# Reordering a two-layer hybrid encoder kernel: state-space masks, first attention chunks, the last mLSTM output and one table store

## The chip, the cores and the metric

The kernel runs on 1 core of one Trainium2 chip. The metric is the device time of one execution in microseconds; before the change it is 2489.29 us, the median of 3 runs (2488.05 to 2492.05).

## What is computed

Two sequences (256 and 1024 tokens, width 1024) go through two layers with shared code. Each layer is, from the reference, cut to what matters:

```python
h = rmsnorm(x)
aq, ak, av, sz, sxbc, sdt, mq, mk, mv, mo, mi, mf = split(h @ w_in)
ya = window_attention(aq, ak, av)      # 4 heads, 2 key heads, keys of the chunk and its two neighbours, relative bias, sink
yb = ssd_mixer(sz, sxbc, sdt)          # y = scan forwards + scan backwards + xs * d_skip; rmsnorm(y * silu(z))
yc = mlstm_mixer(mq, mk, mv, mo, mi, mf)   # sigmoid(o) * rmsnorm per head(h_f + h_b), h = num / den
x = x + concat([ya, yb, yc]) @ w_out
x = x + expert_choice_ffn(rmsnorm(x))  # 16 experts, each takes its top tokens
```

In the scans a chunk of 128 tokens multiplies C Bᵀ by exp(cs[t] - cs[s]), kept on one side of the diagonal. All is float32.

## The kernel before

The 1280 tokens are NC = 10 chunks of 128 (chunks 0 and 1 the short sequence). Every engine's program is written out by hand, one after the other, and the engines meet at counting semaphores: `link` issues an instruction, raises a semaphore and waits for it, `wait_ge` waits for another engine's. So the order of the work is the order of the lines for each engine, and what stands behind a wait waits too. TensorE is PE, VectorE DVE, ScalarE ACT, GpSimd POOL, SyncE SP (it issues most DMAs).

The projections h @ w_in are cut into units (`unit(u)`, L1599), written in turn to the PSUM banks `ps[:, 0]` and `ps[:, 1]`; `evac(u)` on ACT copies a unit out, and unit u+2 waits for that. A layer then has these stages:

- **State-space stage** (`ssd_*`). SP loads for each chunk the cumulative sums, repeated over all partitions, into `SCR` (`cs_load`, L544, two buffers; the load of chunk c waits for the sums of chunk c-2, `y_made`). POOL masks both directions (`ssd_mask`, L643, called `SCR L648` in the profile), DVE subtracts (`ssd_exponents`, L1205), ACT exponentiates (`ssd_exp`, L904), POOL adds the directions (`ssd_both`, L651), DVE multiplies by C Bᵀ (`ssd_weights`, L1210), PE sums (`ssd_products`, `ssd_sum`, L1733 to L1753). POOL's skip product xs * d_skip (L664, into `TMP`) waits for the gated output of the chunk before (`y_gated`), since DVE's `ssd_output` (L1217) uses `TMP`. PE fills the time with three units a chunk; these are units of 512 and 256 columns in chunks 0 to 3 and of 256 columns in chunks 4 to 9. In layer 0, SP also stores a table of relative biases to DRAM ahead of the first load (L560) and reads it back, repeated, after the load of chunk 2.
- **mLSTM stage** (`ml_*`). Per chunk: a load, POOL's masks, eight exponentials on ACT, DVE's `ml_weights`, PE's `ml_sum`, DVE's `ml_read` (frees the PSUM banks that the next `ml_sum` needs), `ml_output` (division, sum of directions, squares for the norm) and `ml_gate`. PE does the last projection units (those of the attention) in between. For the first attention chunks DVE also makes the squares (`attn_square`, L1305, one of 128x384 and one sum) and POOL the norms (`attn_root`, `attn_norm`).
- **First attention chunks** (L1943 to L1974 on PE). Chunks go in `ORDER` (2 to 9, then 0 and 1). Per chunk: `turn_qk` (transposes), `keep_turned` (DVE), `scores(n, j)`, `attn_shift` (DVE), `attn_exps` (ACT, L953), `attn_den` (DVE), `attn_scale` (POOL, L703, called `SCR L708`), `turn_p` (PE, L1851), `keep_p` (ACT, L961, called `MID L967`), and the products with the values in `turn_y(n, 2)`. `turn_y(n, 0)` and `(n, 1)` turn the outputs of the two scans, `keep_y` copies each, `out_proj` is the product with w_out and `add_x` adds x.
- **Passes** n = 1 to 7 (L1975), then two tails: in each, `out_proj(n)` in pieces with the attention of chunks n+1 and n+2, the second norm and the router of chunk n-1 between them.
- **Experts**, whose weights are streamed from DRAM.

## Time and profile before

| | |
|---|---|
| median of 3 runs | 2489.29 us (2488.05 to 2492.05) |
| profiled execution, own time | 2489.63 us |
| its span, first to last instruction | 2487.8 us |
| mean granted TensorE clock | 0.977 |
| busy: PE, DVE, ACT, POOL | 95%, 42%, 23%, 21% of the span |
| PE idle in the state-space, mLSTM, first attention stage of layer 0 | 6.6, 4.0, 7.7 us |

Layer 0 has its state-space stage from 234 to 410 us, mLSTM to 546, the first attention chunks to 600, the passes to 760, the experts to 1240; layer 1 has the same order 1238.4 us later. In the profile's rows a bracket tells how long the engine stood idle before the instruction, and what ended that; "L1568 ps<-X,Y" is a matmul that writes PSUM. One `mm` of float32 is two rows, a transpose one. The granted clock is the share of 2.4 GHz that TensorE was given.

### The profile page before, as it was taken

The page shows a single profiled execution, that of the slowest core. Times are in us where ns is not written, and L with a number is a line of the kernel's source. Part 1 is how long each engine was busy: PE and PEld are TensorE (multiplying, and loading weights), DVE is VectorE, ACT ScalarE, POOL GpSimd, SP SyncE. Part 2 cuts the span into 40 slices and gives each one's busy share as a digit, 9 for nine tenths or more (in the row PEclk, how much of TensorE's full clock was granted, in tenths as well). Part 3 has the DMA queues.
Part 4 walks back from the last instruction along what each step waited for, and adds up shares of the span by engine and source line. Part 5 has one row for each costly group of instructions (what it writes and reads, how often), then busy time and mean ns, then how long its engine had stood idle before and what let it go on. Part 6 is the DMA issues. An engine that isn't in the chain of part 4 may idle for free.

```text
span 2487.8 us, 33972 instructions
## 1 busy us (share of the span) xinstructions
PE 2374.0 (95%) x13534; PEld 1707.6 (69%) x13534; DVE 1036.6 (42%) x2009; ACT 566.3 (23%) x1223; POOL 528.3 (21%) x544
## 2 busy tenths in 40 slices
PE   7999999998998999999889999999999989999997
PEld 4577587874555878887655765878655457888785
DVE  4852445586546111111148424545865561111110
ACT  3220232333331111111032212323433311111110
POOL 1011443134211111111110224432332101211110
PEclk9999999999998999999999999999999989999998
DMA  3102231121227788878421022312212278887882
GB/s 127 37 18 68 81 102 52 60 94 52 77 77 279 243 288 288 282 249 289 101 101 37 17 68 68 105 48 69 85 56 72 85 270 270 292 285 256 279 287 49
DMA packets 149342, 352.22 MB, mean 142 GB/s; under 512 B 9885, under 2 KB 38049, under 8 KB 149186
## 3 DMA queue, kind: packets, MB, share of 16 engines
q1 hardware_dynamic: 134210, 308.11, 34.7%
q0 software_dynamic: 14976, 41.95, 6.8%
q8 instruction: 108, 1.77, 0.3%
q14 instruction: 48, 0.39, 0.1%
HBM read 307.75 MB, written 42.28 MB: 141 GB/s over the span
## 4 chain that ended last, share of the span: by engine, by line
PE 79%; DVE 11%; POOL 3%; ACT 2%; DMA 2%; issue 2%; SPq 0%; POOLq 0%; DVEq 0%; ACTq 0%; PEldq 0%
PE ps L1568 74%; DVE SCR L1040 2%; DVE TMP L1040 2%; POOL SCR L648 1%; PE ps L2091 1%; POOL SCR L653 1%; PE ps L1857 1%; ACT SCR L939 1%; DVE MID L1164 1%; PE ps L1917 1%; DMA SCR<-cs_rows 1%; PE ps L1584 1%; DVE MID L1040 1%; ACT SCR L906 1%; DMA SCR<-m_rows 1%
## 5 line engine op out<-in xcount | busy, mean ns | idle before, releaser
L1568 PE MATMUL ps<-MID,HT 128*128 128x512 f32 (+1 forms) x2176 | 600.5, 497 | 4.3 <-PE ps L1568 3.1
L1568 PE MATMUL ps<-HT,MID 128*128 128x160 f32 (+1 forms) x4192 | 577.5, 304 | 6.4 <-DVE HT L1040 3.4
L1568 PEld LDWEIGHTS ps<-HT,MID 128*128 128x128 f32 (+1 forms) x4192 | 563.6, 188 | 26.2 <-issue 26.0
L1568 PE MATMUL ps<-RING,HT 128*128 128x256 f32 (+2 forms) x2080 | 478.2, 398 | 6.0 <-ACT MID L828 3.5
L1568 PEld LDWEIGHTS ps<-RING,HT 128*128 128x128 f32 (+1 forms) x2080 | 379.7, 194 | 96.1 <-issue 43.2
L1568 PEld LDWEIGHTS ps<-MID,HT 128*128 128x128 f32 (+1 forms) x2176 | 229.1, 152 | 225.9 <-issue 206.0
L1568 PE MATMUL ps<-HT,RING 128*128 128x512 f32 (+1 forms) x960 | 353.9, 526 | 3.0 <-ACT MID L822 3.0
L1049 DVE SCALAR_TENSOR_TENSOR HT<-HT,ps 128x160 f32<-128x160 f32 x128 | 41.1, 321 | 708.2 <-ACT HT L1017 696.0
L1568 PEld LDWEIGHTS ps<-HT,RING 128*128 128x128 f32 x960 | 181.0, 191 | 164.0 <-issue 156.3
L772 POOL DMA_INDIRECT y_prompt<-SCR,idxp x32 | 50.6, 1582 | 675.3 <-ACT SCR L1027 654.1
L1017 ACT ACTIVATE HT<-ps 128x160 f32<-128x160 f32 x128 | 38.9, 304 | 571.3 <-PE ps L1568 560.4
L1040 DVE TENSOR_TENSOR HT<-ps,part 128x512 f32<-128x512 f32 (+1 forms) x180 | 113.7, 632 | 71.5 <-PE ps L1584 24.6
L639 POOL TENSOR_TENSOR SCR<-MID,small 128x512 f32<-128x512 f32 x32 | 40.2, 1257 | 332.8 <-ACT MID L842 268.0
L1040 DVE TENSOR_TENSOR SCR<-SCR,ps 128x512 f32<-128x512 f32 x80 | 55.0, 687 | 129.3 <-POOL SCR L653 96.2
L1568 PE MATMUL ps<-MID 128*64 128x128 f32 (+3 forms) x1136 | 101.2, 312 | 4.3 <-DVE RING L1044 2.3
L1040 DVE TENSOR_TENSOR SCR<-SCR,small 128x1024 f32<-128x1024 f32 (+1 forms) x60 | 58.4, 973 | 95.6 <-POOL SCR L648 94.9
L1568 PEld LDWEIGHTS ps<-MID 64*128 64x128 f32 (+1 forms) x1136 | 75.8, 175 | 28.7 <-issue 18.5
L1022 ACT ACTIVATE SCR<-ps,small 128x512 f32<-128x512 f32 x64 | 44.0, 688 | 214.3 <-PE ps L1568 214.3
L1568 PE MATMUL ps<-MID,SCR 128*128 128x65 f32 (+1 forms) x640 | 79.7, 278 | 9.4 <-DVE TMP L1040 9.2
L708 POOL TENSOR_TENSOR SCR<-SCR,small 128x1536 f32<-128x1536 f32 (+1 forms) x20 | 48.1, 2406 | 178.6 <-DVE small L1340 178.4
L1568 PEld LDWEIGHTS ps<-MID,SCR 128*128 128x128 f32 x640 | 74.8, 192 | 14.6 <-issue 11.5
L1040 DVE TENSOR_TENSOR TMP<-MID,small 128x256 f32<-128x256 f32 (+1 forms) x64 | 27.1, 424 | 132.0 <-PE ps L1568 130.9
(215 smaller groups left out, 2141.6 us busy)
## 6 DMA issues: line engine op xcount, KB each, us to landing
MID<-w_gate SPq DMA_DIRECT2D x32, 2048.0 KB
MID<-w_up SPq DMA_DIRECT2D x32, 2048.0 KB
MID<-w_down SPq DMA_DIRECT2D x32, 2048.0 KB, 15.1
RING<-w_in SPq DMA_DIRECT2D x22, 1024.0 KB, 5.3
SCR<-cs_rows SPq DMA_DIRECT2D x20, 1024.0 KB, 5.1
SCR<-m_rows SPq DMA_DIRECT2D x20, 512.0 KB, 4.0
MID<-w_out SPq DMA_DIRECT2D x8, 1024.0 KB, 6.7
y_sample<-RING SPq DMA_DIRECT2D x16, 512.0 KB, 2.6
```

Of the source, the lines that this page charges most:

```text
L639: link(pool.tensor_tensor(DXS[:, n % 2, d, :].rearrange("p (h e) -> p h e", h=SH), XS[:, c, :].rearrange("p (h e) -> p h e", h=SH), WS[:, ...
L648: link(pool.affine_select(out=v, in_=v, compare_op=ALU.is_ge, fill=NEG, base=0, pattern=[[0, SH], [sgn, P]], channel_multiplier=-sgn), d_m ...
L653: link(pool.tensor_tensor(DM[:, c % 2, 0, :], DM[:, c % 2, 0, :], DM[:, c % 2, 1, :], ALU.add), d_summed)
L708: link(pool.tensor_tensor(v, v, ADEN[n % 2].unsqueeze(2).to_broadcast([P, AH, nk * P]), ALU.mult), pn_made)
L772: pool.indirect_dma_start(yp4, bass.IndirectOffsetOnAxis(ap=idxp[:, e:e + 1], axis=0), YOP[e % 2], None, compute_op=ALU.add, bounds_check= ...
L906: link(act.activation(DM[:, c % 2, d, :], DM[:, c % 2, d, :], ACT.Exp), d_exp)
L939: link(act.activation(v, v, ACT.Exp, bias=U[:, c, d, h:h + 1], scale=-1.0), md_exp if h == MH - 1 else act_chain)
L1017: link(act.activation(THG, ps[:, 2 + f % 2, 0:TOK], ACT.Tanh, scale=0.5), gate_tanh)
L1022: link(act.mul(YO[e % 2][:, hf * 512:(hf + 1) * 512], ps[:, 4 + hf, :], gts[:, e:e + 1]), down_scaled)
L1040: link(dve.tensor_tensor(out, a, b, op), to)
L1049: link(dve.scalar_tensor_tensor(out=out, in0=a, scalar=x, in1=b, op0=op0, op1=op1), to)
L1568: return pe.matmul(out, a, b, start=start, stop=stop)
```

## The change

Six things are moved; nothing is computed otherwise. (1) SP stores the table behind the loads of chunks 0 and 1 instead of ahead of them, and reads it back after the load of chunk 4. (2) POOL makes the masks of chunk c+1 ahead of its wait for `y_gated` and of the skip product of chunk c. (3) ACT copies unit U_QK ahead of the first exponentials, and unit U_ATT-2 ahead of the scaling of the last output. (4) DVE makes half an attention square in each of the mLSTM chunks 1 to 8 instead of a whole one in chunks 1 to 4, and POOL's roots and norms follow. (5) In the first attention chunks ACT copies the turned probabilities of the first chunk (`keep_p(0)`) ahead of the exponentials of the second; on PE `out_proj(0, 1, 6, 8)` and `turn_qk(4)` stand ahead of the turns of the second chunk; DVE and POOL are reordered to fit. (6) The last mLSTM output (`ml_output(9)`) goes to the end of pass 2, its gate to that of pass 3, a memset to that of pass 4; POOL's root for it stands in pass 3. So that both can be under way, the second norm uses column 4 of `ssb` and `rsb`.

POOL at the start of the state-space stage; L648 is the pair of masks, L653 the sum of both directions, L664 (L667 after) the skip product, L616 and L617 the root. Before:

```order
L648 AFFINE_SELECT SCR<-SCR 128x1024 x2
L653 TENSOR_TENSOR SCR<-SCR 128x1024
L664 TENSOR_TENSOR TMP<-MID,part 128x512
L648 AFFINE_SELECT SCR<-SCR 128x1024 x2
L653 TENSOR_TENSOR SCR<-SCR 128x1024
L664 TENSOR_TENSOR TMP<-MID,part 128x512
L648 AFFINE_SELECT SCR<-SCR 128x1024 x2
L616 TENSOR_SCALAR small<-small 128x1
L617 TENSOR_TENSOR small<-small 128x1
```

And now, in the same place:

```order
L648 AFFINE_SELECT SCR<-SCR 128x1024 x2
L653 TENSOR_TENSOR SCR<-SCR 128x1024
L648 AFFINE_SELECT SCR<-SCR 128x1024 x2
L667 TENSOR_TENSOR TMP<-MID,part 128x512
L653 TENSOR_TENSOR SCR<-SCR 128x1024
L648 AFFINE_SELECT SCR<-SCR 128x1024 x2
L667 TENSOR_TENSOR TMP<-MID,part 128x512
L616 TENSOR_SCALAR small<-small 128x1
L617 TENSOR_TENSOR small<-small 128x1
```

The masks of the next chunk have changed places with the skip product, and with the wait ahead of it.

PE in the first attention chunks, from the turns of the first chunk's probabilities (L1857 is `turn_p`, L1835 `turn_qk`, L1869 and L1874 `turn_y` 0 and 1, MID,HT a piece of `out_proj`). Before:

```order
L1857 MATMUL ps<-cstt,SCR 128x128 x8
L1568 MATMUL ps<-RING,HT 128x384 x2
L1568 MATMUL ps<-MID 64x128 x8
L1568 MATMUL ps<-RING,HT 128x384 x2
L1869 MATMUL ps<-cstt,MID 128x128 x4
L1568 MATMUL ps<-MID,HT 128x512 x2
L1857 MATMUL ps<-cstt,SCR 128x128 x6
L1568 MATMUL ps<-MID,HT 128x512 x2
L1874 MATMUL ps<-cstt,MID 128x128 x2
L1857 MATMUL ps<-cstt,SCR 128x128 x6
L1835 MATMUL ps<-cstt,RING 128x128 x3
L1568 MATMUL ps<-MID 64x128 x12
```

Now, with the lines of the changed file:

```order
L1877 MATMUL ps<-cstt,SCR 128x128 x8
L1588 MATMUL ps<-RING,HT 128x384 x2
L1588 MATMUL ps<-MID 64x128 x8
L1588 MATMUL ps<-RING,HT 128x384 x2
L1889 MATMUL ps<-cstt,MID 128x128 x4
L1588 MATMUL ps<-MID,HT 128x512 x4
L1855 MATMUL ps<-cstt,RING 128x128 x3
L1877 MATMUL ps<-cstt,SCR 128x128 x6
L1896 MATMUL ps<-cstt,MID 128x128 x2
L1877 MATMUL ps<-cstt,SCR 128x128 x6
L1588 MATMUL ps<-MID,HT 128x512
L1588 MATMUL ps<-MID 64x128 x12
```

Both pieces of the projection and the turn of chunk 4's keys now stand ahead of the second chunk's turns.

ACT in the same stage (L958 and L959, after L965 and L966, are `attn_exps`; L967, after L974, is `keep_p`). Before:

```order
L958 ACTIVATE SCR,small<-SCR,small 128x256 x4
L959 ACTIVATE small<-small 128x4
L958 ACTIVATE SCR,small<-SCR,small 128x384 x4
L959 ACTIVATE small<-small 128x4
L967 COPY MID<-ps 128x256 x4
L967 COPY MID<-ps 128x384 x4
```

Now:

```order
L965 ACTIVATE SCR,small<-SCR,small 128x256 x4
L966 ACTIVATE small<-small 128x4
L974 COPY MID<-ps 128x256 x4
L965 ACTIVATE SCR,small<-SCR,small 128x384 x4
L966 ACTIVATE small<-small 128x4
L974 COPY MID<-ps 128x384 x4
```

The first chunk's four copies have moved ahead of the second chunk's exponentials.

The diff, cut to its core:

```diff
                     sp.wait_ge(state_made, len(STEPS))
-                    if layer == 0:
-                        sp.wait_ge(state_kept, len(STEPS))
-                        sp.dma_start(btab[:, 0:NREL], table).then_inc(table_stored, 16)
                     for c in range(NC):
                         cs_load(c)
-                        if layer == 0 and c == 2:
+                        if layer == 0 and c == 1:
+                            sp.wait_ge(state_kept, len(STEPS))
+                            sp.dma_start(btab[:, 0:NREL], table).then_inc(table_stored, 16)
+                        if layer == 0 and c == 4:
...
                     for c in range(NC + 1):
+                        if c + 1 < NC:
+                            ssd_mask(c + 1, 0)
+                            ssd_mask(c + 1, 1)
                         if c < NC:
                             if c >= 1:
                                 pool.wait_ge(y_gated, c)
...
-                        if c + 1 < NC:
-                            ssd_mask(c + 1, 0)
-                            ssd_mask(c + 1, 1)
...
                             attn_scale(0)
                             attn_root(4)
                             attn_norm(4)
-                        if c >= 1:
+                            attn_scale(1)
+                            attn_root(5)
+                            attn_norm(5)
+                        if 1 <= c < NC:
                             pool.wait_ge(h_summed, c)
                             rroot(rsb, ssb, MH, 4.0 / HD, 4 * EPS, h_rooted)
-                        if 1 <= c <= 4:
-                            attn_root(c - 1)
-                        if c in (3, 4):
-                            attn_norm(c - 3)
-
-                    attn_scale(1)
+                        if c in (2, 4, 6, 8):
+                            attn_root(c // 2 - 1)
+                        if c in (3, 5):
+                            attn_norm(c // 2 - 1)
...
+                        if n == 3:
+                            pool.wait_ge(h_summed, NC)
+                            rroot(rsb, ssb, MH, 4.0 / HD, 4 * EPS, h_rooted)
...
                     evac(U_QK - 1)
+                    evac(U_QK)
                     ssd_exp(0, 0)
                     ssd_exp(0, 1)
                     for c in range(NC + 1):
-                        if c < NC:
+                        if 1 <= c < NC:
                             evac(U_QK + 3 * c)
...
+                        if c == NC:
+                            evac(U_ATT - 2)
...
                     attn_exps(0)
+                    keep_p(0)
                     attn_exps(1)
-                    keep_p(0)
...
-                        if 1 <= c <= 4:
-                            attn_square(c - 1)
+                        if 1 <= c <= 8:
+                            if c % 2:
+                                attn_product(c // 2)
+                            else:
+                                attn_sum(c // 2 - 1)
...
                     keep_turned(2)
+                    keep_y(0, 1)
                     ml_gate(NC - 2)
-                    keep_y(0, 1)
                     attn_shift(1, 0)
                     attn_den(0)
                     attn_shift(1, 1)
                     keep_turned(3)
                     attn_square(4)
-                    ml_output(NC - 1)
-                    attn_den(1)
-                    attn_square(5)
                     attn_shift(2, 0)
                     keep_y(0, 2)
-                    ml_gate(NC - 1)
+                    attn_den(1)
                     attn_shift(2, 1)
...
                     keep_y(1, 0)
                     take_x(0)
+                    keep_turned(4)
+                    attn_square(5)
                     keep_y(1, 1)
-                    keep_turned(4)
                     keep_y(1, 2)
+                    add_x(0, 1)
+                    attn_den(2)
                     attn_square(6)
-                    attn_den(2)
-                    link(dve.memset(AFF[0][2 * E:3 * E, SEQS[0]:512], -1.0))
...
                         route(n - 1)
+                        if n == 2:
+                            ml_output(NC - 1)
+                        if n == 3:
+                            ml_gate(NC - 1)
+                        if n == 4:
+                            link(dve.memset(AFF[0][2 * E:3 * E, SEQS[0]:512], -1.0))
...
                     out_proj(0, 0, 6, 8)
+                    out_proj(0, 1, 6, 8)
+                    turn_qk(4)
                     turn_p(1, 0)
                     turn_p(1, 1)
-                    out_proj(0, 1, 6, 8)
                     turn_y(1, 1)
                     turn_p(1, 2)
                     turn_p(1, 3)
-                    turn_qk(4)
+                    out_proj(1, 0, 0, 1)
                     turn_y(1, 2)
```

`attn_product` and `attn_sum` are the two instructions of `attn_square`. `turn_y(1, 1)` now also waits for `a_kept` 5, and `turn_qk(4)` for the fourth instead of the fifth copy of `keep_y`, since they share a PSUM bank in the new order.

## Rows read from the trace of the kernel before

**Rows 1.** The page's first line.
```profile
span 2487.8 us, 33972 instructions
```
**Rows 2.** Stretches; columns: length, busy PE, PEld, DVE, ACT, POOL, PEclk, DMA share, GB/s.
```profile
600.00:760.00 160.00, 158.87 (x787) 81.20 (x786) 87.22 (x188) 54.20 (x135) 28.21 (x35) 1.00 0.24 85
...
494.60:501.40 6.80, 6.80 (x30) 5.67 (x30) 6.39 (x13) 2.52 (x7) 4.06 (x6) 0.50 0.25 77
```
**Rows 3.** Timeline at the stage's start in both layers: start, length, engine, what, [idle before].
```profile
250.30 3.69 PE L1568 MATMUL ps<-HT,RING 128*128 128x256 f32 x16 [1.97 <-ACT MID L822]
...
1488.21 3.69 PE L1568 MATMUL ps<-HT,RING 128*128 128x256 f32 x16 [1.01 <-ACT MID L822]
...
1491.83 0.30 PEld L1568 LDWEIGHTS ps<-MID 64*128 64x128 f32 x4 [0.33 <-DVE SCR L1040]
...
234.37 0.40 SPq L560 DMA_DIRECT2D bias_table<-bias  x1
```
**Rows 4.** TensorE's waits: us, times, longest; 232 to 420, 1470 to 1660, whole kernel.
```profile
PE ps L1568 <- DVE TMP L1040: 3.0, 3, 1.3
PE ps L1568 <- ACT MID L828: 1.5, 2, 1.0
...
PE ps L1568 <- DVE TMP L1040: 2.1, 2, 1.5
PE ps L1568 <- ACT MID L828: 2.0, 3, 1.0
...
PE ps L1568 <- DVE TMP L1040: 9.2, 11, 1.5
```
**Rows 5.** Timeline of GpSimd and VectorE in a short chunk, layer 0.
```profile
376.43 1.05 POOL L664 TENSOR_TENSOR TMP<-MID,part 128x512 f32<-128x512 f32 x1 [6.77 <-DVE MID L1040]
...
392.76 1.04 POOL L664 TENSOR_TENSOR TMP<-MID,part 128x512 f32<-128x512 f32 x1 [6.77 <-DVE MID L1040]
...
378.82 1.23 DVE L1040 TENSOR_TENSOR SCR<-SCR,small 128x1024 f32<-128x1024 f32 x1 [2.54 <-POOL SCR L648]
381.10 1.25 DVE L1040 TENSOR_TENSOR SCR<-SCR,small 128x1024 f32<-128x1024 f32 x1 [1.06 <-POOL SCR L648]
```
**Rows 6.** The stretch of one short chunk, from one row load's issue to the next.
```profile
362.15:377.29 15.14, 14.26 (x77) 11.74 (x76) 8.69 (x11) 4.46 (x8) 7.17 (x6) 1.00 0.42 140
```
**Rows 7.** Lines L648 (masks) and L547 (row loads): ns min/median/max; landing.
```profile
L648 POOL TENSOR_SCALAR_AFFINE_SELECT SCR<-SCR x40: 1093/1618/2139, 243.4 to 1633.4; 128x1024 f32<-128x1024 f32 x40
...
DMA to landing us min/median/max: 5.0/5.1/10.4
```
**Rows 8.** Timeline of TensorE and VectorE in mLSTM chunks 2 and 3, layer 0.
```profile
487.50 3.72 PE L1568 MATMUL ps<-RING,HT 128*128 128x256 f32 x16
...
492.94 2.15 PE L1568 MATMUL ps<-MID,SCR 128*128 128x65 f32 x16 [0.84 <-DVE TMP L1040]
...
496.92 5.92 PE L1568 MATMUL ps<-RING,HT 128*128 128x256 f32 x16
...
488.74 0.56 DVE L1040 TENSOR_TENSOR TMP<-MID 128x384 f32<-128x384 f32 x1
```
**Rows 9.** Timeline of the first attention chunks, layer 0, four engines.
```profile
565.89 1.06 PE L1857 MATMUL ps<-cstt,SCR 128*128 128x128 f32 x4 [3.64 <-ACT MID L967]
...
585.53 0.55 PE L1857 MATMUL ps<-cstt,SCR 128*128 128x128 f32 x3 [0.67 <-POOL SCR L708]
...
562.17 0.62 ACT L958 ACTIVATE SCR<-SCR,small 128x384 f32<-128x384 f32 x1 [4.95 <-DVE small L1040]
...
582.73 2.75 POOL L708 TENSOR_TENSOR SCR<-SCR,small 128x1536 f32<-128x1536 f32 x1 [7.96 <-DVE small L1340]
...
564.25 0.17 DVE L1049 SCALAR_TENSOR_TENSOR small<-TMP 128x8 f32<-128x8 f32 x1
...
567.44 0.16 DVE L1040 TENSOR_TENSOR small<-small 128x4 f32<-128x4 f32 x1
```
**Rows 10.** Timeline of VectorE in a pass, layer 0.
```profile
632.92 0.69 DVE L1397 COPY HT<-ps 128x512 f32<-128x512 f32 x1 [2.95 <-PE ps L1917]
```

More of the change, by code:

```diff
@@ L1309, in attn_square, with attn_sum @@
                         tt(SQ, qk, qk, ALU.mult)
+                    def attn_sum(n):
                         link(dve.tensor_reduce(out=QKS[:, n, :], in_=heads(SQ, 6), axis=AX, op=ALU.add), a_squared)
+                    def attn_square(n):
+                        attn_product(n)
+                        attn_sum(n)
                     def keep_turned(n):
```

23 lines of the change are left out of this document (13 added, 10 removed).

## The prediction

> **What bounds the kernel now.** I read the page first, then the busy time of each engine by stage, then the waits of TensorE, then the timelines around each wait. The execution profiled took 2489.63 us, its span is 2487.8 us [rows 1], and the median of the runs is 2489.29, so I work from 2489.6 and take 0.3 off at the end. TensorE is busy in 95% of the span. In the output passes it is as good as full: 158.87 of 160 us [rows 2]. So work taken off another engine pays only where TensorE stands still, and the change touches four such places, in each of the two layers. A second price hangs on the first: a stretch in which the granted clock is 0.50 (1.2 instead of 2.4 GHz), as from 494.6 to 501.4 [rows 2]. The reader should see there that TensorE counts as full and yet does half the work. Each stretch of this kind in the four places came within 3 us of an idle spell of 0.7 us or more.
>
> **Start of the state-space stage.** TensorE stands 1.97 us in layer 0 and 1.01 in layer 1 until ScalarE evacuates a PSUM bank (L822) [rows 3]. That bank had been full for about 7 us (it takes as long to fill one bank of 512 columns); the copy is queued behind the two exponentials of chunk 0, which wait for the row loads. Moved ahead, the copy finds ScalarE idle, so the whole wait goes. What is late next is the product of the weights of chunk 0: in layer 1 the next TensorE step, ssd_products(1) at 1491.83, already waits 0.33 us for VectorE [rows 3]. The chain to that product is not shortened in layer 1, so only about 0.3 us of the 1.01 is kept. In layer 0 the chain starts earlier too, since the store of the table (0.40 us to issue, rows 3) no longer stands ahead of the first row load; layer 0 becomes like layer 1 and keeps about 1.2. The table's load, moved two chunks later, is wanted only 200 us on. **Gain 1.5 us.**
>
> **Short chunks of the state-space stage.** Chunks 4 to 9 have shorter projections. TensorE's idle before L1568 there is 3.0 + 1.5 us in layer 0 and 2.1 + 2.0 in layer 1, released by VectorE's output and by ScalarE's copy L828 [rows 4]. The cycle behind it is read on GpSimd: from one skip product (376.43) to the next (392.76) are 16.33 us [rows 5], while a chunk gives TensorE 14.26 us of work in a stretch of 15.14 [rows 6]. The other engines so fall back 2.1 us a chunk, use up TensorE's lead of some 6 to 7 us in three chunks, and from 374 on TensorE waits for them. In the changed order the masks of chunk c+1 stand ahead of GpSimd's wait for the gated output of chunk c-1. Their rows were requested at the end of the sum of chunk c-1 and take 5.1 us in the median to land [rows 7], so the masks are done while VectorE still makes the output. VectorE can then go from the output straight to both exponents. What falls out of the cycle is the stretch from 376.43 to 378.82 (skip product and first mask, 2.4 us) and VectorE's wait of 1.06 for the second mask [rows 5]: 16.3 - 2.4 - 1.1 = 12.8 us, under TensorE's 14.3. The skip product is now about 9 us later than the load's request, and it is wanted only when the next chunk's sum is made, some 14 us after it. So the idle goes: 4.5 + 4.1 = 8.6 us, less 0.1 for the end of the stage, where the last copy still stands behind the scaling of the last output. **Gain 8.5 us.**
>
> The bound on this: masks and VectorE can hold each other up. A mask takes 1.093 us alone and up to 2.139 when an exponent runs beside it [rows 7]. Now the masks fall on the output instead. If each of the two costs the cycle its extra 1.05 us, it is 14.9 us; TensorE's lead of 6 to 7 us over six chunks forgives about 1 us a chunk, so nothing is lost until 15.3. The Trainium skill (GPSIMD Engine Reference, Specifications) says that GpSimd's SBUF interfaces are shared with VectorE, with contention when a VectorE instruction has two SBUF inputs. By that rule this change moves the masks from two such instructions onto the four in the output; the trace's 1.093 against 2.139 agrees with the rule. The first rival is what this would do at its worst.
>
> **mLSTM loop.** Half of each attention square (0.56 us, rows 8) moves from chunks 1 to 4 into 5 to 8, and half of the normalising on GpSimd with it. At 492.94 TensorE waits 0.84 us for VectorE's read of the chunk before, which had a whole square, 0.56 + 0.55, ahead of it [rows 8]. With half of it gone the wait falls by 0.6; the same in layer 1. In layer 1 two more waits (0.14 and 0.84, at chunks 5 and 6) come from masks queued behind this normalising, which is gone from there: 1.0. In chunks 5 to 8 VectorE waits for exponentials anyway, which hides the half squares. Bounds: 0, and 4.1 us, since of the 9.2 that TensorE waits for these reads in the whole kernel 5.1 lie in the stage before [rows 4]. **Gain 2.2 us.**
>
> **First attention chunks.** TensorE stands 3.64 us at 565.89 [rows 9], since ScalarE exponentiates the second chunk first (from 562.17) and copies the first chunk's turned probabilities after it. Now the copies come first and run at TensorE's pace, and about 0.3 us of the wait is left. The second chunk's exponentials start 1.2 us later, near 563.4, and end near 566.6. The last mLSTM output stood on VectorE between them and the denominator (564.25 to 567.44, rows 9); it is now in a later pass, so the denominator and the scaling on GpSimd still come 1.9 us earlier, near 567.0. The key turn of chunk 4 and the projection that were behind the first turns are ahead of them and fill the time. I carry this on in the new order: first turn of the second chunk near 571, its copies done near 574.3, exponentials of the third chunk to 577.3, denominator to 577.8, scaling (2.75 us, rows 9) to 580.6. So pass 1 reaches turn_p(2,0) near 580.8 instead of 585.53 [rows 9], and **its wait of 0.67 us grows to about 1.9**: that scaling is late next. The gain is 4.7 us, of which 1.7 is the slow clock that followed the 3.64; I count the other 3.0, for two layers **6.0 us**. Bounds: 1 us a layer if VectorE and GpSimd hold each other up on the way, 4.7 if the clock stays whole.
>
> **The passes.** The last output (2.7 us), its gate (0.9), the memset (0.3) and GpSimd's root (1.2) move to the ends of passes 2 to 4. VectorE stands 2.95 us before 632.92 [rows 10], in each pass of this kind, waiting for TensorE; work that makes it 2.2 us late at the head of pass 3 is caught up there. Cost nothing; without that cover, some 2 us a layer.
>
> **The clock.** Where the idle goes, I expect the slow stretch behind it to go too. Its price is read at both levels: sixteen rows of 128x256 take 5.92 us at 496.92, against 3.72 at 487.50 [rows 8]; a slow stretch costs nearly half its length. Behind the waits of the short chunks lie 3.4 + 3.4 us in layer 0 and 6.8 in layer 1: cost 6.0. Behind the waits of mLSTM chunk 3 lie 6.8 and 3.4: cost 4.8. **I count these 10.8 us.** I leave out 3.3 (layer 1, mLSTM chunk 6), 1.6 (layer 0, chunk 7, whose wait is for a load) and 3.3 (attention), where a wait stays or may.
>
> **Sum:** 1.5 + 8.5 + 2.2 + 6.0 = 18.2 us of idle, and 10.8 of clock, 29.0. 2489.6 - 29.0 - 0.3 = **2460.3 us**.
>
> **Rivals.**
> (a) Masks and output hold each other up so far that the cycle stays near 16.3 us. For: both engines touch the same memory at once, up to 2.139 against 1.093 us. Against: it would take 3.5 us a chunk, above the 2.1 that the masks lost before. The 8.5 us and their 6.0 of clock fall out: 2474.8. Chance 0.12.
> (b) The clock falls as often as before, since the stretches of small matmuls stay. For: short waits (0.3 to 0.5 us) remain, and new ones come. Against: no slow stretch in the long chunks, which have the same small matmuls and no idle. 2489.3 - 18.2 = 2471.1. Chance 0.18.
> (c) Slower. GpSimd's masks wait for the row load, and the skip product, the root and the sum of exponentials are queued behind that wait. From a landing to VectorE's reads for the output are 12.8 us, and TensorE asks for those reads 26 us after the request (a whole short chunk and the projections of the next). If a load lands over 13 us after its request, each chunk is late by the rest, in some 16 chunks. At 16 us that is 48 us lost, against 14.5 of the other gains: 2489.3 + 48 - 14.5 = 2523. The median is 5.1 and the longest of twenty 10.4 [rows 7], so 0.02.
> (d) The change does not do what it says in the attention part: the scaling of the third chunk is later than I have it and the passes start as before: 2460.3 + 6 = 2466.3. Chance 0.08.
>
> **Numbers.** Forecast 0.60, rivals as given. The low end takes the 6.6 us of clock that I left out and 2 of the bounds: 2451. The high end reaches (b) and (a), 2475. A measurement of this kernel can tell about 0.2% from no change, 5 us. Faster by more than that: all but (c) and a mix of (a) with (b) and (d), 0.95; the same 0.03; slower 0.02.
>
> **What would show it.** The wait for L822's bank is gone and ssd_products(1) waits some 0.6 us for VectorE; no wait of TensorE on VectorE's TMP or L828 in the short chunks, and skip products no longer 16.3 us apart but at TensorE's pace, near 14.3; 0.25 us instead of 0.84 at mLSTM chunk 3; no 3.6 us wait at the third turn of the first chunk, but one of 1 to 2.5 us at the first turn of the third; passes as full as before. I am wrong if the short chunks still show those waits, or if the clock is at 0.50 for as long as before in the same places.

## The result and the profile after

The changed kernel takes 2461.28 us in the median of four runs (2457.20 to 2464.66), against 2489.32 for the kernel before: a ratio of 0.9885, 95% interval 0.9868 to 0.9903. The prediction was 2460.3. The profiled execution took 2460.58 us. First its page and its stretches. The columns are those of [rows 2]; the boundaries are, in each layer, TensorE's first `turn_keys` (start of the mLSTM work), its first `turn_y`, the middle of its second turn of the third attention chunk (1.35 us behind the start of the first turn, in both kernels), and the last `turn_y(n, 0)`. In layer 0 of the kernel before these are 419.6, 541.9, 586.9 and 736.6 us, where the section on the time before has the rounder 410, 546, 600 and 760.

```profile
span 2458.7 us, 33972 instructions
```
```profile
0.00:413.70 413.70, 395.67 (x1785) 273.10 (x1785) 228.31 (x310) 112.91 (x195) 111.52 (x112) 0.99 0.21 68
413.70:533.45 119.75, 116.23 (x849) 98.82 (x849) 77.91 (x169) 42.95 (x108) 31.59 (x48) 0.99 0.21 71
533.45:574.40 40.95, 36.24 (x194) 19.81 (x195) 32.69 (x64) 14.42 (x40) 17.05 (x21) 1.00 0.24 91
574.40:724.08 149.68, 148.57 (x776) 77.25 (x774) 77.42 (x156) 55.66 (x140) 32.92 (x38) 1.00 0.22 79
724.08:1637.55 913.47, 877.05 (x4954) 652.84 (x4952) 345.68 (x617) 169.06 (x325) 183.26 (x164) 0.98 0.49 166
1637.55:1755.54 117.99, 114.56 (x849) 97.61 (x849) 76.57 (x167) 42.95 (x108) 31.79 (x48) 1.00 0.21 72
1755.54:1796.50 40.96, 36.25 (x195) 19.82 (x196) 33.87 (x66) 14.44 (x40) 17.11 (x22) 1.00 0.24 91
```

The same stretches of the kernel before, cut at the same instructions:

```profile
0.00:419.56 419.56, 395.92 (x1784) 271.83 (x1785) 212.88 (x312) 113.05 (x195) 109.61 (x112) 0.99 0.20 67
419.56:541.87 122.31, 119.35 (x849) 101.20 (x849) 77.61 (x166) 43.28 (x109) 32.34 (x48) 0.96 0.21 70
541.87:586.88 45.01, 37.51 (x194) 20.79 (x195) 36.19 (x73) 14.13 (x40) 18.25 (x23) 0.96 0.21 82
736.60:1657.52 920.92, 881.39 (x4954) 655.31 (x4952) 330.53 (x619) 169.25 (x325) 181.79 (x164) 0.98 0.49 165
```

Layer 1 has 122.56 us for the mLSTM loop and 45.24 for the first attention chunks. So the 29.1 us between the spans lie in three places. Both sides are one execution each: that of before has a mean granted clock of 0.977, as low as any of the 40 runs of before for which it is known (median 0.981), so that what these differences say of the clock is an upper end.

| place | predicted, both layers | by the stretches, layer 0 + layer 1 |
|---|---|---|
| up to the first `turn_keys` (start and short chunks) | 1.5 + 8.5 + 6.0 = 16.0 | 5.9 + 7.4 = 13.3 |
| mLSTM loop | 2.2 + 4.8 = 7.0 | 2.6 + 4.6 = 7.2 |
| first attention chunks | 6.0 | 4.1 + 4.3 = 8.4 |
| passes | 0 | 149.68 in both kernels |

**Short chunks.** GpSimd and VectorE in a short chunk of layer 0, which answers [rows 5]:

```profile
368.94 2.58 POOL L648 TENSOR_SCALAR_AFFINE_SELECT SCR<-SCR 128x1024 f32<-128x1024 f32 x2 [2.83 <-DMA SCR<-cs_rows]
373.67 2.01 POOL L667 TENSOR_TENSOR TMP<-MID,part 128x512 f32<-128x512 f32 x1 [2.14 <-DVE MID L1047]
...
388.17 2.02 POOL L667 TENSOR_TENSOR TMP<-MID,part 128x512 f32<-128x512 f32 x1 [2.15 <-DVE MID L1047]
```
```profile
368.42 0.69 DVE L1047 TENSOR_TENSOR TMP<-ps,small 128x512 f32<-128x512 f32 x1
369.14 1.44 DVE L1047 TENSOR_TENSOR TMP<-TMP 128x512 f32<-128x512 f32 x1
370.61 0.69 DVE L1047 TENSOR_TENSOR TMP<-ps,small 128x512 f32<-128x512 f32 x1
...
373.56 3.21 DVE L1047 TENSOR_TENSOR SCR<-SCR,small 128x1024 f32<-128x1024 f32 x2
```

The masks (L648) now wait for the row load and for nothing else, and both stand ahead of the output. The skip products (L667) are 14.5 us apart instead of 16.3. VectorE goes from the output straight into both exponents (`x2`). And the two engines do hold each other up: 1.44 us for the output's operation `TMP<-TMP` beside a mask, which takes 0.69 in the kernel before; 2.01 instead of 1.05 for the skip product beside the exponents. The operation that reads PSUM keeps its 0.69 beside the masks (370.61). The lines as wholes, answering [rows 7]:

```profile
L648 POOL TENSOR_SCALAR_AFFINE_SELECT SCR<-SCR x40: 1091/1349/2136, 242.1 to 1608.5; 128x1024 f32<-128x1024 f32 x40
...
L667 POOL TENSOR_TENSOR TMP<-MID,part x20: 1045/2012/2015, 253.0 to 1625.5; 128x512 f32<-128x512 f32 x20
...
DMA to landing us min/median/max: 5.1/5.4/10.1
```

**TensorE's waits**, answering [rows 3, 4, 8, 9]: first of the whole kernel (us, times, longest), then single ones on the timeline.

```profile
PE ps L1588 <- DVE TMP L1047: 5.3, 13, 0.8
...
PE ps L1877 <- POOL SCR L708: 3.7, 2, 1.9
```
```profile
252.04 0.49 PE L1588 MATMUL ps<-MID 64*128 64x128 f32 x4 [0.94 <-DVE SCR L1047]
...
413.70 0.63 PE L1798 MATMUL ps<-cstt,MID 128*128 128x128 f32 x4 [1.20 <-ACT MID L833]
...
479.29 1.97 PE L1588 MATMUL ps<-MID,SCR 128*128 128x65 f32 x16 [0.84 <-DVE TMP L1047]
...
486.76 1.97 PE L1588 MATMUL ps<-MID,SCR 128*128 128x65 f32 x16 [0.17 <-DVE TMP L1047]
...
553.79 0.82 PE L1877 MATMUL ps<-cstt,SCR 128*128 128x128 f32 x4 [0.39 <-ACT MID L974]
...
573.05 0.55 PE L1877 MATMUL ps<-cstt,SCR 128*128 128x128 f32 x3 [1.86 <-POOL SCR L708]
```

The wait for L822's bank is gone, and `ssd_products(1)` waits 0.94 us (0.87 in layer 1). The waits for VectorE's reads fell from 9.2 to 5.3 us and none is left in the short chunks. The third turn of the first attention chunk waits 0.39 instead of 3.64, the first turn of the third 1.86 instead of 0.67. In the mLSTM loop the wait at sum 3 fell from 0.84 to 0.17 us (486.76), but the one at sum 2 rose to 0.84 (479.29); in the kernel before it is:

```profile
484.56 1.97 PE L1568 MATMUL ps<-MID,SCR 128*128 128x65 f32 x16 [0.51 <-DVE TMP L1040]
```

**The clock.** In the four places of the change (start of the stage, short chunks, mLSTM loop, first attention chunks) only two stretches at 0.50 are left, both in layer 0: 6.8 us from 254.0 and 3.4 us from 520.3. Before there were nine, 40.9 us long in all.

### The profile page after: what moved, and what is told of

It is laid out like the page before. It is cut to its first block, busy times and chain, and to the rows that moved or that the text cites. A ratio compares the mean times of both kernels' runs of the same rounds, so it can differ in the third digit from the quotient of the medians.

```text
span 2458.7 us, 33972 instructions
## 1 busy us (share of the span) xinstructions
PE 2358.7 (96%) x13534; PEld 1698.8 (69%) x13534; DVE 1068.0 (43%) x2009; ACT 565.4 (23%) x1223; POOL 529.8 (22%) x544
## 4 chain that ended last, share of the span: by engine, by line
PE 85%; DVE 9%; ACT 2%; DMA 2%; issue 1%; POOL 1%; SPq 0%; DVEq 0%; POOLq 0%; ACTq 0%; PEldq 0%
PE ps L1588 79%; DVE SCR L1047 2%; PE ps L2115 1%; DVE TMP L1047 1%; PE ps L1877 1%; DVE MID L1171 1%; PE ps L1939 1%; ACT SCR L946 1%; DMA SCR<-cs_rows 1%; PE ps L1604 1%; DMA SCR<-m_rows 1%; DVE SCR L1056 1%; DVE HT L1047 0%; ACT SCR L965 0%; PE ps L1798 0%
## 5 line engine op out<-in xcount | busy, mean ns | idle before, releaser
L1588 PE MATMUL ps<-RING,HT 128*128 128x256 f32 (+2 forms) x2080 | 466.8, 391 | 2.5 <-DVE RING L1051 1.3
L1588 PEld LDWEIGHTS ps<-RING,HT 128*128 128x128 f32 (+1 forms) x2080 | 372.7, 190 | 86.1 <-issue 37.1
L1047 DVE TENSOR_TENSOR SCR<-SCR,small 128x1024 f32<-128x1024 f32 (+1 forms) x60 | 77.4, 1291 | 34.8 <-POOL SCR L648 32.8
L616 POOL TENSOR_SCALAR small<-small 128x1 f32<-128x1 f32 (+1 forms) x80 | 31.3, 391 | 251.8 <-ACT HT L999 136.6
```

Source lines behind the costliest of these rows:

```text
L616: link(pool.tensor_scalar(out[:, 0:n], src[:, 0:n], mul, eps, ALU.mult, ALU.add))
L1047: link(dve.tensor_tensor(out, a, b, op), to)
L1588: return pe.matmul(out, a, b, start=start, stop=stop)
```

## The experiments

My theory was the prediction's: other engines made TensorE wait, the clock fell behind those waits, and both prices were paid. The rivals: the clock follows the small matmuls and not the idle; the parts of the change need each other; the half squares do nothing, since the profile after shows VectorE full in mLSTM chunks 3 to 8 and TensorE as idle in that loop as before (3.5 and 3.4 us against 3.0 and 3.1). The kernels ran in three groups (a, b, c), each with runs of before on the same chip, whose medians are 2484.59, 2486.43 and 2486.82 us.

### Parts alone

**a1_masks**, before with one edit:

```diff
                     for c in range(NC + 1):
+                        if c + 1 < NC:
+                            ssd_mask(c + 1, 0)
+                            ssd_mask(c + 1, 1)
                         if c < NC:
...
-                        if c + 1 < NC:
-                            ssd_mask(c + 1, 0)
-                            ssd_mask(c + 1, 1)
```

> Before with the masks of chunk c+1 moved ahead of GpSimd's wait for the gated output, and nothing else of the change. Theory of the prediction: the waits of the short chunks go (8.5 us) and the slow clock behind them too (6.0 us): 14.5 us faster. Rival, the clock follows the small matmuls and not the idle: 8.5 us faster, and stretches at 0.50 as long as before in chunks 4 to 9. Rival, masks and VectorE hold each other up: no change, skip products 16.3 us apart.

Measured: 2472.88 us, ratio 0.9950 (0.9937 to 0.9964), so 12 us faster. From the sum of chunk 6 to the first `turn_keys`, in before, then in a1_masks (both layers each):

```profile
359.09:419.56 60.47, 55.09 (x282) 45.64 (x281) 32.40 (x46) 20.95 (x38) 27.36 (x24) 0.94 0.16 53
1597.00:1657.52 60.52, 54.93 (x283) 45.82 (x281) 32.24 (x46) 20.95 (x38) 27.35 (x24) 0.94 0.16 53
```
```profile
359.27:412.90 53.63, 51.72 (x283) 43.96 (x281) 33.88 (x43) 19.69 (x36) 24.23 (x22) 1.00 0.18 61
1589.65:1643.30 53.65, 51.74 (x283) 43.99 (x282) 33.68 (x43) 19.74 (x36) 24.80 (x22) 1.00 0.19 60
```

6.8 and 6.9 us less, 13.7 together, near the 14.5 predicted for idle and clock. By the rows, 7.1 of it is idle (length less busy) and 6.6 is busy time. The masks do it alone. The whole kernel gained 2 us less than the stretch.

**a2_attn** is the change without the masks, the copies moved ahead, the table and the half squares (the hunks of the first attention chunks and the passes). Its core, on ScalarE, VectorE and TensorE:

```diff
                     attn_exps(0)
-                    attn_exps(1)
                     keep_p(0)
+                    attn_exps(1)
...
-                    ml_output(NC - 1)
...
+                        if n == 2:
+                            ml_output(NC - 1)
...
                     out_proj(0, 0, 6, 8)
+                    out_proj(0, 1, 6, 8)
+                    turn_qk(4)
                     turn_p(1, 0)
                     turn_p(1, 1)
-                    out_proj(0, 1, 6, 8)
```

> Before with the new order of the first attention chunks and the last mLSTM output in the passes, whole squares and all else as before. Theory of the prediction: 3.0 us of idle in each of two layers, and the slow clock behind the wait of 3.64 us (3.3 us in both layers) which the prediction left out: 6.0 to 9.3 us faster. Rival, the passes start as late as before: 0. Rival, the last output makes the passes late: 4 us less than that.

Measured: 2474.14 us, ratio 0.9954 (0.9940 to 0.9968), about 11 us faster (10.5 by the medians). From the first `turn_y` to the third chunk it takes 41.9 and 41.0 us against 45.0 and 45.2, the passes 150.4 and 149.7; in layer 0 a slow stretch of 3.4 us lies across the boundary between the two and makes them 1.7 longer in sum. The order does what it says without the other parts.

**a4_half**, before with

```diff
-                        if 1 <= c <= 4:
-                            attn_square(c - 1)
+                        if 1 <= c <= 8:
+                            if c % 2:
+                                attn_product(c // 2)
+                            else:
+                                attn_sum(c // 2 - 1)
```

and GpSimd's roots and norms spread as in the change.

> Before with each attention square split in two halves in the mLSTM loop (chunks 1 to 8 instead of 1 to 4), with GpSimd's part spread the same way, nothing else. Theory of the prediction: 2.2 us of idle less and 4.8 us of slow clock less: 7 us faster. Rival, read from the profile of the changed kernel: VectorE is full in chunks 3 to 8, so each half square shows as a wait of 0.4 us, the idle is the same, and only the clock may gain: 0 to 4.8 us faster.

Measured: 2480.24 us, ratio 0.9982 (0.9973 to 0.9991), 4.5 us faster. The mLSTM loop in both layers:

```profile
419.03:536.90 117.87, 114.57 (x849) 97.51 (x849) 76.32 (x164) 42.95 (x108) 31.61 (x48) 1.00 0.21 72
1651.75:1769.58 117.83, 114.56 (x848) 97.51 (x849) 76.78 (x165) 42.95 (x108) 31.50 (x48) 1.00 0.21 72
```

The loop is 4.4 and 4.7 us shorter, more than either side expected of it. TensorE's idle (length less busy) is 3.3 in both, about as in before (3.0 and 3.1), and its busy time is 4.8 and 4.9 less, by the clock. The whole kernel's gain fits the second theory and the loop's own the first; which of the two terms it is, the fillings below tell. A part of the gap between 4.5 and 9.1 is the pair of executions: a4_half's profile is the fastest of its eleven runs (2476.99), that of before (2489.63) is above every run beside the group.

**b1_masks_back** is the changed kernel with the reverse of a1_masks' edit.

> The changed kernel with the masks put back behind the skip product, all else of the change kept. From a1_masks, which was 11.7 us faster than before: 11.7 us slower than the changed kernel. If the parts of the change overlap (the clock of one part pays for another), less than 8; if they need each other, more than 15. TensorE's waits for VectorE's output and for ScalarE's copies come back in chunks 7 to 9 (4 to 4.5 us of idle in each layer).

Measured: 2471.55 us, ratio 0.9944 (0.9930 to 0.9957). The changed kernel's ratio is 0.9885, so the masks are worth about 15 us there (0.0059 x 2486), some 6 us either way by the two intervals. TensorE's waits of 0.55, 1.24 and 1.15 us ahead of sums 7 to 9 are back in layer 0, and the stretch from sum 6 takes 62.2 and 59.9 us. So the parts add as far as these runs can tell: 12 + 11 + 4.5 for the three alone, 28 for the change. The table store and the copies moved ahead have no run of their own.

### Filling the waits

If the clock falls behind idle spells, it should stay up when TensorE has something to do in them. `keep_clock(bank, n)` of the kernel makes n matmuls of 128x384 whose result nobody reads.

**a3_fill**, before with

```diff
+                        if c >= 7:
+                            pe.wait_ge(proj_read, U_QK + 3 * c + 2)
+                            keep_clock((U_QK + 3 * c + 3) % 2, 1 if c == 7 else 2)
                         ssd_sum(c)
...
+                        if (layer, c) in ((0, 3), (1, 3), (1, 6)):
+                            pe.wait_ge(proj_read, U_ATT + NC + c)
+                            keep_clock((U_ATT + NC + c + 1) % 2, 1)
                         ml_sum(c)
...
                     for h in range(AH):
+                        if h == 2:
+                            pe.wait_ge(a_kept, 3)
+                            keep_clock(3, 5)
                         turn_p(0, h)
```

> Before, with nothing moved: in the waits of the state-space sums 7, 8 and 9, of mLSTM sum 3 (and 6 in layer 1) and of the third turn of the first attention chunk, TensorE makes matmuls of 128x384 into a free bank (1, 2, 2, 1 and 5 of them, estimated at 0.64 us each), whose result nobody reads. The idle is as long as before, but filled. If the clock falls because of idle spells: the slow stretches behind these waits go (392, 409, 494.6, 566, 1631, 1733, 1757; 34 us long in all), so up to 17 us faster, less about 1 us where fillers are longer than the wait. Rival, the clock falls because of the small matmuls: 0 to 2 us slower.

Measured: 2497.92 us, ratio 1.0049 (1.0036 to 1.0063), slower. The short chunks show a fault of mine:

```profile
378.74 1.65 PE L1568 MATMUL ps<-cstt 128*128 128x384 f32 x2 [4.52 <-ACT MID L828]
```

The bank that I took is free only when a copy queued on ScalarE is done, so the filling itself waited 4.5 us; that stage says nothing. The two others are a fair test, since nothing waited there. The mLSTM loop of both layers, with the first attention chunks of layer 0 between them:

```profile
425.91:545.28 119.37, 115.47 (x850) 97.80 (x851) 76.88 (x165) 42.95 (x108) 32.10 (x48) 1.00 0.21 71
545.28:590.57 45.29, 39.35 (x205) 21.66 (x205) 37.73 (x76) 14.42 (x40) 18.68 (x23) 1.00 0.21 82
1667.91:1787.70 119.79, 116.35 (x853) 98.10 (x853) 76.78 (x166) 42.96 (x108) 31.95 (x48) 1.00 0.20 71
```

One or two matmuls in the loop and five ahead of the third turn keep the clock at 1.00 in both. The loop is 2.9 and 2.8 us shorter for it, of 10.2 us of slow clock in each layer. The attention stretch is not shorter at all: 45.3 against 45.0. TensorE's waits took the time back: the one for the scores of the third chunk is 1.56 us long here (at 573.55) and 0.32 in before.

**c3_fill** mends the fault: the same, but in the state-space stage with bank 2, which nobody uses there, so without a wait.

```diff
+                        if c == 8:
+                            keep_clock(2, 1)
                         for u in range(U_QK + 3 * c, U_QK + 3 * c + 3):
                             unit(u)
                         if c + 1 < NC:
                             ssd_products(c + 1)
+                        if c >= 7:
+                            keep_clock(2, 1 if c == 7 else 2)
                         ssd_sum(c)
```

> a3_fill with its fault mended: in the state-space stage the filling matmuls of 128x384 go into bank 2, which nobody reads there, so they wait for no copy. They stand ahead of sums 7, 8 and 9 (1, 2, 2) and of the first projection of chunk 8 (1); mLSTM sums 3 (and 6 in layer 1) and the third turn of the attention as in a3_fill (1, and 5). Nothing is moved against before. If the slow clock is set off by idle spells: no stretch at 0.50 in chunks 7 to 9, in the mLSTM loop and in the first attention chunks (34 us in before), and 8 to 15 us faster than before (the mLSTM part was 119.4 us long in a3_fill against 122.3; the attention part was 45.3 with and without slow clock, so it gives nothing). Rival, it comes with the small matmuls: slow stretches in chunks 7 to 9 as before, and 0 to 5 us faster from the mLSTM part alone.

Measured: 2485.91 us, ratio 1.0001 (0.9991 to 1.0010). From sum 6 to the first `turn_keys`:

```profile
359.14:419.20 60.06, 56.14 (x294) 45.79 (x293) 32.25 (x46) 20.93 (x38) 27.32 (x24) 1.00 0.16 53
1598.29:1658.60 60.31, 56.38 (x295) 45.82 (x293) 32.23 (x46) 20.93 (x38) 27.31 (x24) 1.00 0.16 53
```

The clock is at 1.00 throughout, as the theory says, and the time is what it was: 60.1 and 60.3 against 60.5 and 60.5. What set it is seen on GpSimd, whose skip products follow each other as before, whatever TensorE does:

```profile
376.49 1.05 POOL L664 TENSOR_TENSOR TMP<-MID,part 128x512 f32<-128x512 f32 x1 [6.77 <-DVE MID L1040]
...
392.82 1.04 POOL L664 TENSOR_TENSOR TMP<-MID,part 128x512 f32<-128x512 f32 x1 [6.78 <-DVE MID L1040]
```

That is 16.33 us, as in [rows 5]. So in the kernel before the slow clock of this stage cost nothing, and the matmuls put in did not either. The whole kernel says the same: the 11 runs of c3_fill have a mean granted clock of 0.984 to 0.986, the 15 of before beside them 0.979 to 0.984, and the times agree within 0.1%. In the mLSTM loop c3_fill is shorter (121.0 and 119.4 us), in the first attention chunks of layer 0 longer (46.9, with a slow stretch of 3.4 us in another place). My expectation of 8 to 15 us was wrong, by the error of adding its price to that of the idle as if either could be had alone. The table has the other profiles too (length in us, behind it how long the clock was at 0.50):

| kernel, layer | short chunks | mLSTM loop | first attention chunks |
|---|---|---|---|
| before, 0 and 1 | 60.5 (6.8), 60.5 (6.8) | 122.3 (10.2), 122.6 (10.2) | 45.0 (3.4), 45.2 (3.4) |
| c3_fill, 0 and 1 | 60.1 (0), 60.3 (0) | 121.0 (3.4), 119.4 (0) | 46.9 (3.4), 45.0 (0) |
| a2_attn, 0 and 1 | 60.0 (6.8), 60.3 (0) | 120.4 (6.8), 120.9 (3.4) | 41.9 (1.9), 41.0 (0) |
| a4_half, 0 and 1 | 61.8 (6.8), 60.3 (3.4) | 117.9 (0), 117.8 (0) | 45.6 (6.8), 45.4 (6.8) |
| changed kernel, 0 and 1 | 53.2 (0), 53.2 (0) | 119.8 (3.4), 118.0 (0) | 41.0 (0), 41.0 (0) |

With the old order of the masks the stage takes 59.9 to 62.2 us in all profiles but a3_fill's, and some 60 both with 6.8 us of slow clock and with none; with the new order the eight profiles that have it give 52.6 to 53.6, and in none did the clock fall there. In the mLSTM loop slow clock does cost time, but not always the half that one row loses in [rows 8]: 2.9 of 10.2 us in before (against a3_fill), 1.9 of 3.4 in the changed kernel (119.8 against 117.9 in b4_fill), 0.9 of 3.4 in c1_all (117.9 against 117.0 in c2_all_fill). The full half is paid in the passes. In b1_masks_back 3.4 us of slow clock fell there in layer 1 and none in layer 0; from the first turn of the third chunk to the last `turn_y(n, 0)`:

```profile
576.23:727.26 151.03, 149.91 (x779) 78.03 (x780) 78.22 (x157) 56.06 (x140) 33.98 (x41) 1.00 0.22 78
1805.46:1958.19 152.73, 151.61 (x780) 78.90 (x781) 77.90 (x157) 56.06 (x140) 33.98 (x41) 0.99 0.22 78
```

That is 1.70 us for 3.4.

**b4_fill** is the changed kernel with

```diff
+                            if c == 0:
+                                keep_clock(2, 1)
                             ssd_products(c + 1)
...
+                        if (layer, c) in ((0, 2), (0, 7), (1, 4)):
+                            pe.wait_ge(proj_read, U_ATT + NC + c)
+                            keep_clock((U_ATT + NC + c + 1) % 2, 1)
                         ml_sum(c)
```

> The changed kernel with one matmul of 128x384 (estimated at 0.64 us), whose result nobody reads, in TensorE's wait ahead of ssd_products(1) in both layers, and in the waits of the mLSTM sums 2 and 7 of layer 0 and 4 of layer 1; banks and semaphores such that it waits for nothing. If slow clock is set off by these spells: the stretches at 254.0 and 520.3 (6.8 and 3.4 us) go and the kernel is up to 5 us faster. Rival, these stretches come with the small matmuls or by chance: 0 to 1 us slower, slow clock in all as long as in the changed kernel (80 us).

Measured: 2455.26 us, ratio 0.9873 (0.9858 to 0.9888). The stretches at 254 and 520 are not there. The changed kernel has 0.9885 and 0.9886, with intervals that overlap this one, and in its own second profile (c0_after, below) both stretches were missing too. So the gain of some 3 us isn't shown.

### Going further

**b3_act** is the changed kernel with the products of the squares on ScalarE:

```diff
                     for c in range(NC):
+                        if c in (1, 3, 5, 7):
+                            act.wait_ge(a_squared, c // 2)
+                            link(act.activation(SQ, Z[:, ORDER[c // 2], 0:384], ACT.Square), act_chain)
                         if c + 1 < NC:
                             ml_exp(c + 1, 0)
...
-                            if c % 2:
-                                attn_product(c // 2)
-                            else:
+                            if c % 2 == 0:
                                 attn_sum(c // 2 - 1)
```

> The changed kernel with the products of the four attention squares of the mLSTM loop made by ScalarE (one activation of 128x384, at the head of chunks 1, 3, 5 and 7) and only the sums left on VectorE. Theory that VectorE's full turns are what TensorE waits for in chunks 2 to 8: 0.56 us less in each of four turns, the waits of 0.4 us there go: 1.5 to 3 us faster over two layers. Rival, VectorE waits for exponentials of ScalarE, which now come later: 0 to 2 us slower.

Measured: 2453.99 us, ratio 0.9874 (0.9859 to 0.9889). The mLSTM loop:

```profile
412.11:529.32 117.21, 114.44 (x849) 97.53 (x849) 75.10 (x163) 45.04 (x112) 30.70 (x48) 1.00 0.21 73
1631.82:1748.65 116.83, 114.48 (x849) 97.52 (x849) 75.04 (x163) 45.04 (x112) 30.66 (x48) 1.00 0.21 73
```

Against 118.3 and 118.1 in c0_after, which has no slow clock there either, the loop is 1.1 and 1.2 us shorter: VectorE was what TensorE waited for. The square takes ScalarE 0.52 us in a turn in which it waits for masks. The ratio of the whole kernel is not told apart from the changed kernel's; the gain shows in the loop alone.

**b5_two** is the changed kernel with the last copy ahead of the last scaling, and the first turns of pass 1 later:

```diff
+                        if c == NC:
+                            evac(U_ATT - 1)
                         if c >= 1:
                             act.wait_ge(y_rooted, c)
...
-                    evac(U_ATT - 1)
...
-                        out_proj(n, 0, 2, 3)
+                        out_proj(n, 0, 2, 3 if n > 1 else 5)
                         if n + 1 < NC:
                             turn_p(n + 1, 0)
-                        out_proj(n, 0, 3, 4)
+                        if n > 1:
+                            out_proj(n, 0, 3, 4)
...
-                        out_proj(n, 0, 4, 5)
+                        if n > 1:
+                            out_proj(n, 0, 4, 5)
```

> The changed kernel with two waits taken on: the last copy of the state-space stage ahead of the scaling of the last output on ScalarE (TensorE's 1.2 us there), and the first turns of the third attention chunk two steps of the projection later in pass 1 (TensorE's 1.86 us there, a step is 0.93). Theory: both waits go, 3.0 us a layer, 6 us faster. Rival, something else is late next (the ones of V from GpSimd at the stage's end, the copies of the turned probabilities in pass 1): less than 2 us faster.

Measured: 2451.18 us, ratio 0.9860 (0.9845 to 0.9875). In layer 0:

```profile
411.02 0.63 PE L1799 MATMUL ps<-cstt,MID 128*128 128x128 f32 x4 [0.61 <-ACT MID L833]
...
570.82 0.87 PE L1878 MATMUL ps<-cstt,SCR 128*128 128x128 f32 x6
...
572.98 0.66 PE L1940 MATMUL ps<-cstt,HT 128*128 128x128 f32 x4 [0.44 <-ACT HT L1007]
```

The wait of 1.86 us is gone and one of 0.44 behind it is new. At the stage's end 0.61 stays, the copy itself. By the stretches that is 0.6 us before the first `turn_keys` (52.62 from sum 6), 0.9 up to the boundary in the third chunk (40.09) and 0.3 behind it (149.33), 3.6 in both layers, where I expected 6: half of the first wait was not the queue but the copy. (The first turn of the third chunk itself comes no earlier, 39.6 us behind the first `turn_y` in both kernels; it now has two more steps of the projection ahead of it.) The ratio is 0.0025 under the changed kernel's, 6 us, but the two intervals leave nearly 6 us either way, so it can't be told from the 3.6.

**c0_after** (the changed kernel again), **c1_all** (b3_act and b5_two together) and **c2_all_fill** (c1_all and one filling matmul in bank 2 ahead of `ssd_products(1)`) ran on one chip.

> The changed kernel once more, beside the kernels of this call on one chip: 28 us faster than before, as measured first (a ratio of 0.9885).

> The changed kernel with b3_act and b5_two together. If their gains add (3.9 and 6.7 us against the changed kernel by the ratios): 10 us faster than the changed kernel, 2447. If both gained the same slow clock: 2451, as b5_two alone.

> c1_all with the one filling matmul ahead of ssd_products(1) of b4_fill. Its wait of 0.9 us is filled, so it costs nothing; if the slow clock behind it is set off by the wait, the stretch near 254 is gone and the kernel is 0 to 3 us faster than c1_all. Rival: the same within 1 us.

| kernel | median, us | range of runs | ratio to before, 95% |
|---|---|---|---|
| c0_after | 2455.89 | 2452.52 to 2460.40 | 0.9886 (0.9867 to 0.9905) |
| c1_all | 2450.71 | 2448.20 to 2453.11 | 0.9861 (0.9844 to 0.9877) |
| c2_all_fill | 2448.40 | 2446.50 to 2449.44 | 0.9856 (0.9840 to 0.9872) |

c0_after repeats the ratio: 31 us less than before here, by a ratio of medians of 0.9876, inside the interval. c1_all is 5 us faster than the changed kernel, not 10. The 10 were taken from ratios of whole kernels; by the stretches b3_act gave 2.3 us and b5_two 3.6, 5.9 together, which fits. Both gains are there in c2_all_fill: its mLSTM loop takes 117.1 and 117.0 us as in b3_act (c0_after 118.3 and 118.1), the other places what they do in b5_two within 0.4. The filling matmul is hidden, and in c2_all_fill's profile no stretch at 0.50 is left in the four places of either layer, where that of c1_all has three. **c2_all_fill is the fastest version, 7.5 us under the changed kernel and 38 under before**; its last 2 us over c1_all are within the spread.

## Why the prediction was right, and where not

- **Total.** 2460.3 against 2461.28, and the forecast case came: faster than before by far more than 0.2%. That it is within 1 us is luck, as the parts show.
- **Short chunks, 8.5 + 6.0.** From sum 6 to the first `turn_keys`: 60.47 + 60.52 before, 2 x 53.21 after, 14.6 us less, of which 8.0 is idle and 6.6 busy time. The mechanism and the sum were right; a1_masks and b1_masks_back show that it is the masks. "The idle goes, and then the clock" was wrong as two separate prices: c3_fill gives back the clock alone and wins nothing. The cycle over GpSimd and VectorE set the length, and slow clock only used up what would have been idle. Both could be counted only because the cycle fell below TensorE's own time at full clock.
- **Rival (a), contention.** The cost was there, 0.75 us in an operation of the output and 0.96 in a skip product, but the skip products came 14.5 us apart, TensorE's own pace, inside the bound of 14.9 us. The rule named there (GPSIMD Engine Reference, Specifications, in the Trainium skill) agrees down to the operand: VectorE's operation with one input in PSUM took 0.69 us beside the masks, that with both in SBUF 1.44.
- **Rival (b), small matmuls.** Not so: the fillings kept the clock up, though the small matmuls stayed. In c3_fill, instead of the nine stretches of before, there are two short ones (3.4 us each, layer 0); in a3_fill none in the mLSTM loop and the attention part. What stays open is which idle spell lets the clock fall. The wait of 0.94 at 252.04 was followed by 6.8 us at 0.50, the one of 1.20 at 413.70 by none, and c0_after has no slow stretch behind the former.
- **Rival (c), late loads.** The longest landing was 10.1 us, under the 13 from which it would cost.
- **Start of the stage, 1.5.** The idle fell by just that: 1.97 + 1.01 + 0.33 to 0.94 + 0.87. But "waits some 0.6 us for VectorE" was too low, and in the profiled execution the slow stretch of 6.8 us behind the wait of 0.94 took it back and more: up to the sum of chunk 6 both layers together lost 1.3 us instead of gaining 1.5.
- **End of the stage, a loss of 0.1.** The wait there grew by 0.6 in layer 0 (0.61 to 1.20), by 0 in layer 1; it is inside the 14.6 above.
- **mLSTM loop, 2.2 + 4.8.** 7.2 in the changed kernel, 9.2 in a4_half. With the clock at 1.00 the loop takes 119.4 and 119.8 with whole squares (a3_fill) and 117.9 and 117.8 with halves (a4_half): 3.5 us for the halves in both layers, and the 2.9 + 2.8 between 122.3 and 122.6 and a3_fill for the clock. So both terms were right in kind, but that their sum came out is partly luck: the 4.8 of clock were half the length of only 10.2 us of the slow clock there, and all 20.5 us of it cost 5.7. The step "VectorE waits for exponentials anyway, which hides the half squares" failed: waits of 0.84, 0.43, 0.41 and 0.58 us for VectorE stand at sums 2, 4, 6 and 7 of layer 0 (before: 0.51, 0, 0 and 0.72), and b3_act takes another 2.3 us off by moving the products away.
- **First attention chunks, 6.0.** Measured 8.4. The steps carried on through the new order gave 4.7 a layer and were nearly right (4.1 and 4.3; the wait of 1.86 was put at 1.9), so rival (d) did not come. What failed is the deduction, "of which 1.7 is the slow clock": a3_fill has 45.3 us there with the clock at 1.00 throughout, so the slow clock had cost nothing and there was nothing to take off.
- **Passes, nothing.** 149.68 us in both kernels, with the last output in them.

The start of the stage was 2.8 us too high and the attention part 2.4 too low, and they cancel; the total was better than its parts.

## What to carry to other kernels

Ask of every slow-clock stretch whether TensorE sets the pace there. If a cycle through other engines does, filling the waits raises the clock and wins nothing; shortening the cycle wins idle and clock loss together. Where TensorE alone sets the pace, as in this kernel's passes, a slow stretch costs half its length (1.70 of 3.4 us); where the two are close, as in its mLSTM loop, a quarter to about half. One or two matmuls without a reader, in a wait and in a bank that needs no copy, took the slow stretches of that loop away in the profiles; that they make the whole kernel faster is not shown (c3_fill 1.0001, b4_fill and c2_all_fill within the spread). And a profile's idle beside slow clock is too small a measure of how late the others are: TensorE at half speed waits less (7.5 us in the first attention chunks of before, against 5.9 and 3.4 filled in a3_fill).

## What the runs showed of the hardware

- The slow stretches differ from one execution to the next of the same kernel. The profile of before shown here has a mean granted clock of 0.977; the 39 runs of before beside the experiments have 0.977 to 0.984, with a median of 0.981. A stretch at 254 us is there in one profile of the changed kernel and missing in the other, behind the same wait.
- The slow stretches stand behind short idle spells. In the profiles of before, the changed kernel, a1_masks, a2_attn, a4_half, b1_masks_back, b3_act, b5_two and c1_all the four places hold 33 slow stretches; 30 begin within 3 us of the end of an idle spell of 0.58 to 3.64 us, the other three inside the spell of 3.6 us in the first attention chunks of the old order. One matmul of 0.7 us in such a spell was followed by no slow stretch in a3_fill's mLSTM loop, where the same spells had one in before. But most spells of that size are followed by none: about 110 of some 140 in these nine profiles.
